# Token rows of the second and third mixture of experts moved through DRAM by index, and weight chunks laid with 8192 bytes in a row on a partition

**Profiler page.** One profiled execution on the slowest core, in us unless ns is written; L12 is line 12 of the kernel. 1 busy time (PEld: TensorE's weight loads), 2 busy tenths in 40 slices (PEclk: granted clock), 3 DMA queues, 4 the chain that ended last, 5 costly groups with the idle time before them and its releaser, 6 DMA issues. The chain is left out here.

```text
span 2792.8 us, 33525 instructions
## 1 busy us (share of the span) xinstructions
PE 2182.6 (78%) x13787; PEld 1209.8 (43%) x13787; DVE 738.5 (26%) x1904; ACT 450.7 (16%) x858; POOL 27.1 (1%) x27
## 2 busy tenths in 40 slices
PE   2596796677689999999479877777777544689997
PEld 1284464456633333333355633332332432656664
DVE  0107204684300100001436410000001245332223
ACT  1204102460110000000215210000000114111111
POOL 0000000000000000000100000000000000000000
PEclk9698898888789999999789989999999776789998
DMA  7820123982179999999420169999999110169995
GB/s 243 269 70 21 31 79 114 319 269 93 61 272 371 384 395 392 389 396 391 159 76 1 61 242 362 378 383 360 374 375 378 55 64 30 61 230 312 329 313 188
DMA packets 310414, 648.70 MB, mean 232 GB/s; under 512 B 14796, under 2 KB 197873, under 8 KB 310258
## 3 DMA queue, kind: packets, MB, share of 16 engines
q1 hardware_dynamic: 302052, 625.40, 61.3%
q10 hardware_dynamic: 5326, 10.60, 1.0%
q0 software_dynamic: 2880, 10.49, 1.0%
HBM read 637.01 MB, written 9.44 MB: 231 GB/s over the span
## 5 line engine op out<-in xcount | busy, mean ns | idle before, releaser
L1747 PE MATMUL PS<-ring,AREA 128*32 128x512 f32 x4608 | 508.5, 596 | 1.1 <-DMA ring<-moe_w_up_in 1.1
L1995 PE MATMUL PS<-ring,AREA 128*64 128x512 f32 x1536 | 351.9, 603 | 108.5 <-DMA ring<-moe_w_up_in 53.2
L132 PE MATMUL PS<-ring,AREA 128*128 128x256 f32 (+2 forms) x1496 | 331.3, 384 | 9.8 <-PEq L88 9.8
L132 PEld LDWEIGHTS PS<-ring,AREA 128*128 128x128 f32 x1496 | 285.2, 192 | 55.1 <-issue 17.1
L1747 PEld LDWEIGHTS PS<-ring,AREA 128*32 128x32 f32 x4608 | 144.4, 110 | 327.8 <-issue 319.8
L1995 PEld LDWEIGHTS PS<-ring,AREA 128*64 128x64 f32 x1536 | 120.3, 138 | 333.8 <-issue 331.7
L132 PE MATMUL PS<-AREA 128*128 128x128 f32 (+3 forms) x1384 | 222.7, 322 | 13.1 <-DVE AREA L2086 7.2
L485 PE MATMUL PS<-IDENT,AREA 128*128 128x128 f32 (+1 forms) x286 | 58.9, 395 | 176.6 <-PEq L88 176.6
L132 PEld LDWEIGHTS PS<-AREA 128*128 128x128 f32 (+2 forms) x1384 | 168.5, 191 | 35.8 <-issue 17.6
L1983 PE MATMUL PS<-ring,AREA 128*64 128x256 f32 (+1 forms) x1280 | 169.2, 423 | 9.2 <-DVE AREA L2108 8.4
L2100 DVE TENSOR_TENSOR AREA<-AREA,PS 128x512 f32<-128x512 f32 (+1 forms) x32 | 17.0, 553 | 593.4 <-issue 468.4
(11 more groups left out here) (322 smaller groups left out, 1637.9 us busy)
## 6 DMA issues: line engine op xcount, KB each, us to landing
ring<-moe_w_gate_in SPq DMA_DIRECT2D x128, 1024.0 KB, 8.1
ring<-moe_w_up_in SPq DMA_DIRECT2D x128, 1024.0 KB, 10.1
ring<-moe_w_down_in SPq DMA_DIRECT2D x128, 1024.0 KB, 8.8
ring<-ada_w_in SPq DMA_DIRECT2D x48, 1024.0 KB, 11.8
ring<-w_gate_in SPq DMA_DIRECT2D x32, 1024.0 KB, 5.9
ring<-w_up_in SPq DMA_DIRECT2D x32, 1024.0 KB, 10.4
ring<-w_down_in SPq DMA_DIRECT2D x32, 1024.0 KB, 7.8
ring<-w_ada_in SPq DMA_DIRECT2D x24, 1024.0 KB, 6.9
```

The source lines that it names most:

```text
L132: ins = pe.matmul(out, left, right, start=first and i == 0, stop=last and i == len(pairs) - 1, skip_group_check=True)
L1747: ins = pe.matmul(K.PS[32 * j:32 * j + 32, bank, :], left[:, k, b * P + 32 * j:b * P + 32 * j + 32], w[i // 2][:, i % 2, half * 512:half * ...
L1995: ins = pe.matmul(K.PS[i * C:i * C + C, first_bank + half, :], left(i, 2 * c + k), pair[i][:, k, half * 512:half * 512 + 512], start=c == ...
```

**Starting point.**

- median of 3 runs: 2784.6 us (2783.24 to 2787.2)
- profiled execution, its own time: 2794.61 us
- its span: 2792.8 us
- busy: PE, PEld, DVE, ACT, POOL: 78%, 43%, 26%, 16%, 1% of the span
- HBM read, written: 637.01 MB, 9.44 MB
- weight matmuls of the second mixture (L1995), first to last start: 1628.1 to 2157.3 us, 1536 records
- weight matmuls of the third mixture (L1983), first to last start: 2461.7 to 2768.3 us, 1280 records
- weight chunks of 1 MB (1,048,576 bytes) in the second, the third mixture: 192, 96

**Reference program.**

```python
# routed_moe (first block: 16 experts, w_gate and w_up 1024x1024, w_down 1024x1024)
# hierarchical_moe (second block: 32 experts, w_gate and w_up 1024x256, w_down 256x1024)
...
    _, local = lax.top_k(in_group, TOP_K)              # TOP_K = 2 experts per token
    expert = (grp[:, None] * EXPERTS_PER_GROUP + local).astype(jnp.int32)
...
    x_pad = jnp.concatenate([h2d, jnp.zeros((1, d_), h2d.dtype)], axis=0)
    xb = x_pad[row_tok].reshape(n_blocks, MOE_BLOCK, d_)

    def expert_block(args):
        xblk, e = args
        hid = jax.nn.silu(xblk @ w_gate[e]) * (xblk @ w_up[e])
        return hid @ w_down[e]

    yb = lax.map(expert_block, (xb, block_e)).reshape(n_rows, d_)
    out = jnp.zeros((n_tok + 1, d_), F32).at[row_tok].add(yb * row_w[:, None])
    return out[:n_tok]
```

**Modification.** Both mixtures get the scheme of the first. The 256 token rows are written to a DRAM tensor once. For each pair TensorE makes a list of token numbers with one-column products, VectorE turns it into two lists of 128 integers (which token row to fetch, which output row to write; places without a token get an index past the bound, which the DMA skips), GpSimd fetches the rows by an indirect DMA two pairs ahead and writes the pair's outputs by another, and TensorE turns the fetched rows with 8 transposes. `scatter`, `gather`, `add`, the weighted selection and the final pass "gated experts' sum" go; `outputs_by_token` now runs for all three mixtures, with 4 indirect fetches of 128 rows for the 256 tokens, and the scaling by the routing weights happens after it. Beside each group of weight products TensorE does the small work of another pair. The chunks of both mixtures are laid so that each partition takes 8192 contiguous bytes of a matrix: two successive rows of 4096 bytes, or eight of 1024 (the diff shows `pair_chunk`); the transposes pick every second or every eighth column to match. 2 MB of zeros are written once to the output rows in DRAM, ahead of the first mixture.

```diff
+def pair_groups(E):
+    groups = []
+    for q in range(E // 2):
+        groups.append(("gate", q))
+        if q:
+            groups.append(("down", q - 1))
+        groups.append(("up", q))
+    return groups + [("down", E // 2 - 1)]
+
+
 def pair_order(E, F):
-
-
-    NG, ND = F // CHUNK_COLS, (4 if F == D else 1)
-    part = lambda m, q, n: [(m, 2 * q + i, c) for c in range(n) for i in range(2)]
-    order = []
-    for q in range(E // 2):
-        order += part("gate", q, NG)
-        if q:
-            order += part("down", q - 1, ND)
-        order += part("up", q, NG)
-    return order + part("down", E // 2 - 1, ND)
+    return [(m, 2 * q + i, c) for m, q in pair_groups(E) for c in range(F // 256) for i in range(2)]
+
+
+FAR = 4096.0
...
+    Q, FT, steps = E // 2, F // P, F // 256
     flat = lambda a: a.rearrange("p a n -> p (a n)")
-    XG = rows(16, 4).rearrange("p (s a) n -> p s (a n)", a=2)
-    HID, HIDT, GS, Y = (flat(rows(a, 2)) for a in (20, 22, 24, 26))
-    SEL, SELW, SELT = rows(28, 2), rows(30, 2), rows(40, 2)
-    order = pair_order(E, F)
-    place = {chunk: i + 1 for i, chunk in enumerate(order)}
-
-    done = lambda m, q: place[(m, 2 * q + 1, (ND if m == "down" else NG) - 1)]
+    two = lambda a: [flat(rows(a, 2)), flat(rows(a + 2, 2))]
+    XG, XT, HID, Y = two(8), two(16), two(20), two(40)
+    HIDT = flat(rows(24, 2))
+    SEL = flat(rows(26, 1))
+    width = min(F, 512)
+    halves = F // width
...
+            def tokens_of_places(q):
                 pe.wait_ge(selected.sem, selected.at(q + 1))
-                bank = bank_for(("selt", q, 0))
-                for t in range(NT):
-                    ins = pe.transpose(bank[:, t * P:t * P + P], SELW[:, q % 2, t * P:t * P + P], K.IDENT[:, :])
+                bank = bank_for(("list", q, 0))
+                ins = products(pe, bank[:, 0:1], [(SEL[:, t * P:t * P + P], K.FARTOKEN[:, t:t + 1])
+                                                  for t in range(NT)])
                 ins.then_inc(util.sem, util.up())
+
+            def turn_rows(q, half):
+                if half == 0:
+                    pe.wait_ge(K.pair_gathered[q % 2], 16 * (before + q // 2 + 1))
+                bank = bank_for(("rows", q, half))
+                for k in range(4):
+                    ins = pe.transpose(bank[:, k * P:k * P + P], row_columns(XG[q % 2], 4 * half + k), K.IDENT[:, :])
+                ins.then_inc(util.sem, util.up())
+
...
+            def row_columns(x, k):
+                if F == D:
+                    return x.rearrange("p (c j a) -> p c a j", c=4, a=2)[:, k // 2, k % 2, :]
+                return x.rearrange("p (j a) -> p a j", a=KT)[:, k, :]
+
...
+            def whole_rows(first_bank, left, between, c, n):
+                pair = [K.take(pe), K.take(pe)]
                 for half in range(2):
+                    for k in range(2):
+                        for i in range(2):
+                            ins = pe.matmul(K.PS[i * C:i * C + C, first_bank + half, :],
+                                            left[:, (2 * c + k) * P + i * C:(2 * c + k) * P + i * C + C],
+                                            pair[i][:, k, half * 512:half * 512 + 512],
+                                            start=c == 0 and k == 0, stop=c == n - 1 and k == 1,
+                                            skip_group_check=True)
+                            if half == 1 and k == 1:
+                                ins.then_inc(released.sem, released.up())
+                between(c)
+
+            def whole_matrix(bank, left, between):
+                pair = [K.take(pe), K.take(pe)]
+                for k in range(KT):
                     for i in range(2):
+                        ins = pe.matmul(K.PS[i * C:i * C + C, bank, 0:F],
+                                        left[:, k * P + i * C:k * P + i * C + C], pair[i][:, k, :],
+                                        start=k == 0, stop=k == KT - 1, skip_group_check=True)
+                        if k == KT - 1:
+                            ins.then_inc(released.sem, released.up())
+                between(0)
+
-            def gather(q):
...
-                    bank = bank_for(("gather", q, half))
-                    for k in range(4):
-                        ins = products(pe, bank[:, k * P:k * P + P],
-                                       [(H2[:, t, (4 * half + k) * P:(4 * half + k + 1) * P],
-                                         SEL[:, q % 2, t * P:t * P + P]) for t in range(NT)])
-                    ins.then_inc(util.sem, util.up())
...
-            def scatter(q):
-
-                pe.wait_ge(copied.sem, copied.at(q + 1))
-                        bank = bank_for(("scatter", q, 2 * t + half))
-                        pe.matmul(bank, SELT[:, q % 2, t * P:t * P + P], Y[:, half * 512:half * 512 + 512],
-                                  start=True, stop=True).then_inc(util.sem, util.up())
...
+            tokens_of_places(0)
+            turn_rows(0, 0)
+            turn_rows(0, 1)
+            tokens_of_places(1)
             for q in range(Q):
+                def beside_gate(c):
+                    if q and c < turns:
+                        turn_hidden(q - 1, c)
+                def beside_down(c):
+                    if q + 1 < Q and steps == 1:
+                        turn_rows(q + 1, 0)
+                        turn_rows(q + 1, 1)
+                def beside_up(c):
+                    if q == 0 and steps == 1:
+                        turn_rows(1, 0)
+                        turn_rows(1, 1)
+                    if q + 1 < Q and steps > 1 and c < 2:
+                        turn_rows(q + 1, c)
+                    if q + 2 < Q and c == min(2, steps - 1):
+                        tokens_of_places(q + 2)
+                for half in range(2):
+                    read(("rows", q, half))
                 if q:
                     pe.wait_ge(silus.sem, silus.at(q))
+                group("gate", XT[q % 2], beside_gate)
                 if q:
+                    for i in range(turns):
+                        read(("turn", q - 1, i))
+                    if q > 1:
+                        pe.wait_ge(left_half.sem, left_half.at(q - 1))
+                        pe.wait_ge(right_half.sem, right_half.at(q - 1))
+                    group("down", HIDT, beside_down)
                     pe.wait_ge(hidden.sem, hidden.at(q))
+                group("up", XT[q % 2], beside_up)
...
+        @block.gpsimd
+        def _(g):
+            def fetch(q):
+                g.wait_ge(placed.sem, placed.at(q + 1))
+                if q > 1:
+                    g.wait_ge(util.sem, util.at(number[("rows", q - 2, 1)] + 1))
+                g.indirect_dma_start(XG[q % 2], None, K.ROWS_IN[0:NT * P, :],
+                                     bass.IndirectOffsetOnAxis(ap=K.PLACE[:, 2 * (q % 4):2 * (q % 4) + 1], axis=0),
+                                     bounds_check=NT * P - 1, oob_is_err=False).then_inc(K.pair_gathered[q % 2], 16)
+            def put(q):
+                g.wait_ge(left_half.sem, left_half.at(q + 1))
+                g.wait_ge(right_half.sem, right_half.at(q + 1))
+                g.indirect_dma_start(K.ROWS_OUT[0:E * C, :],
+                                     bass.IndirectOffsetOnAxis(ap=K.PLACE[:, 2 * (q % 4) + 1:2 * (q % 4) + 2], axis=0),
+                                     Y[q % 2], None, bounds_check=E * C - 1, oob_is_err=False
+                                     ).then_inc(K.outputs_put[q % 2], 16)
+            g.memset(XG[0], 0.0).then_inc(K.cleared.sem, K.cleared.up())
+            g.memset(XG[1], 0.0).then_inc(K.cleared.sem, K.cleared.up())
+            g.wait_ge(K.cleared.sem, K.cleared.at(2))
+            g.wait_ge(K.rows_written, K.arrived["rows_written"] + 16 * NT)
+            fetch(0)
+            fetch(1)
+            for q in range(Q):
                 if q:
+                    put(q - 1)
+                if q + 2 < Q:
+                    fetch(q + 2)
+            put(Q - 1)
...
+            def places(q):
+                bank = take_util(v, ("list", q, 0))
+                v.tensor_scalar(K.PLACEF[:, 0:1], bank[:, 0:1], -1.0, FAR, ALU.mult, ALU.add)
+                drained_util(v.tensor_scalar(K.PLACEF[:, 2:3], bank[:, 0:1], 0.0, FAR, ALU.is_equal, ALU.mult),
+                             ("list", q, 0))
+                u = number[("list", q, 0)]
+                v.wait_ge(util_drained[u % 2].sem, util_drained[u % 2].at(u // 2 + 1))
+                v.scalar_tensor_tensor(K.PLACEF[:, 1:2], K.PLACEF[:, 2:3], float(q * P), K.TOKEN[:, 0:1],
+                                       ALU.add, ALU.add).then_inc(own.sem, own.up())
+                v.wait_ge(own.sem, own.last())
+                v.tensor_copy(K.PLACE[:, 2 * (q % 4):2 * (q % 4) + 2], K.PLACEF[:, 0:2]
+                              ).then_inc(placed.sem, placed.up())
+                v.wait_ge(placed.sem, placed.last())
...
-            def add(q):
-                for t in range(NT):
```

(201 more changed lines are left out.)

177 lines of the change are left out of this document (51 added, 126 removed).

**Forecast.** TensorE was taken to bound the third mixture, the weight stream the second. Savings of 58 to 69 and 33 to 57 us, less 19 given back, made 72 to 107; 82 was taken: 2702 us, range 2670 to 2740.

**Outcome.** New time over old: 0.972, so faster.

The changed kernel takes 2706.49 us (median of 4 runs, 2703.69 to 2714.59) against 2785.9 us (2783.24 to 2788.48): a ratio of 0.972 with a 95% interval of 0.9696 to 0.9744, 79.4 us less.

A forecast was written before the change was run, and what follows sets the result against it.

The forecast's parts named there:

- The third mixture was bound by TensorE: Third mixture: TensorE takes 19.75 us a pair; without scatter and gather (7.7 us) about 13.5, and the stream becomes the limit.
- The new small work: TensorE, each pair: eight added transposes and a one-column list, put at 2 us.
- The new limit is set by the size of the contiguous pieces: Weight stream: 408 GB/s with 4096-byte pieces against 321 with mostly 1024-byte ones; longer pieces may give 430.
- The second mixture streams without its sags: Second mixture: stream sags to 335 GB/s during gather and scatter; held at 408 or 430, 33 to 57 us saved.
- the forecast's 408 and 430: Weight stream rates in GB/s: 408 as seen with 4096-byte pieces, 430 as longer pieces may give.
- The third mixture saves 58 to 69 us: Third mixture: its 307 us become about 249 at 408 GB/s or 238 at 430.
- the price of the rows: Third mixture's stream: rows counted as about 0.26 MB a pair beside 6.3 MB of weights.
- the stream's start and end: Third mixture: the whole stream taken at 408 or 430 GB/s, with no separate term for its start and end.
- The sums behind 249 and 238 us, and behind 497 and 473: Stage times at 408 and 430 GB/s: third mixture from 307 us to 249 and 238, second from 530 to 497 and 473.
- the ring: Weight buffer in the third mixture's sum: its first 6 MB are taken as already there when the stage starts.
- Starts and ends give back 19 us, 5 for each of the four: Mixture starts (list, 5.9 us indirect fetch, transposes) and ends (put and fetch for matmuls): 5 us each, 19 in all.
- The way to the other side: Late indirect transfers (10.3 us at worst) hold TensorE in 24 pairs; 8192-byte pieces reach only 340 GB/s; near 2810 us; slower 0.03.

The follow-up runs named there:

- the row scheme alone: The changed kernel's row scheme in both mixtures with the chunk layout of before (4096- and 1024-byte pieces), against the kernel before: 2749.76 us, ratio 0.9863.
- Two kernels with the same instructions in that stage: Kernel before with only the new chunk layout, 2842.1 us; the same with the third mixture's gather on successive columns, 2779.62 us.

**Why the forecast held, and which of its terms were off.**

The forecast was 2702 us; 2706.5 was measured, 79.4 us below the kernel before. The main cause is the weight stream of the two mixtures, in two steps that need each other. Without gather and scatter on TensorE, and with the old chunk layout, the kernel took 2749.8 us, 38 less than before. With the 8192-byte pieces on top it took 43 us less again; on the old scheme the same pieces were worth 8 us.

**The third mixture was bound by TensorE, and taking gather and scatter out makes the weight stream the limit.** Right. Before, a pair took 19.75 us with 3.84 us of gather and 3.89 of scatter and no wait for weights. After, TensorE waits 37.5 us in that mixture for weights, and with the row transposes done twice, 22 us more of TensorE over the two mixtures, the kernel took only 3 us longer. The new small work was priced at 2 us a pair; it takes 1.77, 1.16 of row transposes and 0.61 of one-column products.

**The new limit is set by the size of the contiguous pieces.** Right. The comparison that isolates it is the third mixture: 306.6 us before; 306.6 with the 8192-byte pieces and the old scheme, its gather reading successive columns (its products then meet the wrong weight rows, the work is the same); 284.5 with the row scheme and the old layout; 258.0 with both. Relieved of gather and scatter, TensorE follows the stream, and the stream ran at about 363 GB/s in pieces that are mostly 1024 bytes, and at about 403 in pieces of 8192 bytes, rows beside them in both. The Trainium skill, "DMA: Bandwidth & Descriptors", section Specifications, puts the smallest transfer for line rate at 512 bytes or more. The measurement here differs: pieces of mostly 1024 bytes cost a tenth of the rate and those of 4096 bytes (409 GB/s against 420) another 3%.

**The second mixture streams without its sags.** Inside the range: 33 to 57 us were forecast, 43.9 measured. With the row scheme alone it took 498.8 us at 409 GB/s with no sag, so 30.4 of the 43.9 us are the sags, where the engines' share fell to 0.85 while TensorE was busy with gather and scatter, and the other 13.5 are the longer pieces. Two kernels with the same instructions in that stage took 512.1 and 520.2 us, so each of the two parts is known to some 8 us only. The level came out at 420 GB/s, between the forecast's 408 and 430.

**The third mixture saves 58 to 69 us.** Wrong in size: 48.6. Two terms of it failed. The first is the price of the rows, which were counted by their bytes, 10 us in the whole stage. With the same indirect transfers issued but no row moved, the stage took 239.6 us instead of 258.0, so the rows cost 18.4 us: their packets take 5.0% of the engines' time for 4.3% of the bytes, places without a token still make a packet each, and beside them the weights run at 404 GB/s in place of 414. The second is the stream's start and end, which the forecast took at the full rate. The stage ran at 263 GB/s in its first 21 us and at 267 in its last 17, against 403 between, which by these rates costs about 13 us (an estimate).

**The sums behind 249 and 238 us, and behind 497 and 473.** They don't follow from the amounts given. The third mixture's 16 pairs at 6.55 MB, less the 6.3 MB that the ring already holds, are 98.6 MB: 242 us at 408 GB/s and 229 at 430. The same sum for the second, 205.5 MB less 6.3, gives 488 and 463 us. The forecast's figures lie 7 to 10 us above these, with no term for it, and that covers much of the slow starts and ends that it left out. So the hit in the second mixture, 485.3 us, is in part luck.

**Starts and ends give back 19 us, 5 for each of the four.** Wrong in size (four times 5 are 20): 6.9. The starts cost 1.7 and 2.4 us more, the ends 1.5 and 1.3. The estimate took the indirect fetch as pure addition. On the quiet queue the first transposes began 3.3 us after the fetch was issued, not 5.9, and it replaced a gather that ran at half the clock in the same place: 32 records in 5.39 us, where the steady gather takes 3.84 (mean granted clock 0.52 in the 20 us around it). At the end the put and four fetches replaced a scatter, its additions and the final pass of gating.

The two misses, at least 9 us too much saved in the third stream and 12 too much given back at the starts and ends, cancel; that the total came out nearer than its parts is luck.

**The way to the other side: rows that land late and hold TensorE in every pair, and 8192-byte pieces no faster than 340 GB/s.** Neither came. Landings in the changed kernel took 7.9 us in the median and 10.0 at most, but each fetch is issued two pairs ahead: TensorE waited for rows 3.8 us in all in the third mixture and not at all in the second, beyond the two starts. The pieces streamed at 403 and 420 GB/s. The end near 2810 us was also too low for its own terms: 60 us lost in the second mixture, some 8 saved in the third and 19 given back are about 2856.

**What the layout does to TensorE's operands.** The forecast priced the transposes of the fetched rows from others with successive columns and gave the step of two or eight columns no price. In the changed kernel that did little harm: 8 transposes take 1.16 us with the step of eight and 1.09 without, though their mean weight load rose from 141 to 194 ns. But in the kernel with the new layout and the old gather, whose 16 products a pair load the token rows as stationary operand at that step, it doubled the gather from 3.84 to 7.88 us and made the kernel 54 us slower than before; with successive columns in that one place it took 2779.6 us, 8 below before. The Trainium skill, "SBUF — State Buffer", section "Door 1: The DMA port swizzle (why `[64,N]` ≈ `[32,N]`)", says that SBUF has 16-byte cachelines, so that float32 operands may be read with a step of up to 4 elements for free. For the gather the trace nearly agrees: a step of 8 bytes cost 0.20 us in 3.84, one of 32 bytes 4.04. For the transposes it differs: a step of 8 bytes already raised their mean weight load from 141 to 207 ns.

**What to carry to other kernels.**

When an engine is taken off the critical path, find out at once what the next limit is in that stage and what lowers it: here the relieved stage ran into the rate of 1024-byte pieces, and the two changes together (79 us) were worth twice what the better one was alone (38 us). Give a stream's slow start and end a term of their own, 13 us in the third mixture here. A weight layout with longer contiguous pieces moves its step into another operand, so look at which engine reads that operand, and how often. Count small indirect transfers by packets, empty places among them, and expect them to slow the big stream beside them.

**What the runs showed of the hardware beyond what was expected.**

- A stationary operand read at a 32-byte step doubled a stretch of 128x128 float32 products (3.84 to 7.88 us, mean weight load 192 to 335 ns) at the full granted clock; at an 8-byte step it took 4.04 us. Eight transposes of other data with the same 32-byte step took 1.16 us against 1.09, their mean weight load 194 ns against 141, and 207 at an 8-byte step.
- Rates of one core's full weight stream with row transfers beside it: 363 GB/s with mostly 1024-byte pieces (share 1.06), 409 with 4096-byte pieces (share 1.03), 420 with 8192-byte pieces (share 1.01), and 403 with 8192-byte pieces where the rows come about twice as densely (3.84 MB in 220 us against 3.51 in 460).
- An indirect DMA whose indices are out of bounds still has its packets: 3883 for 27 transfers with almost every index out of bounds, against 3886 for the 27 that move rows; they carry 0.03 MB against 3.84, and take 1.2% of the engines' time against 5.0%.
